# A hybrid decoder trunk on eight cores: a new memory map, own buffers for the FFN weights, weights in long runs, and one product moved from GpSimd to VectorE

## The chip, the cores and the metric

The kernel runs on one Trainium2 chip, on 8 cores. Each core holds one of the 8 prompt sequences and 16 of the 128 sample sequences, with a full copy of the weights in device memory; no core waits for another. The metric is device time in microseconds of the slowest core. Engines are called PE (TensorE), ACT (ScalarE), DVE (VectorE), POOL (GpSimd) and SP (SyncE, which issues transfers).

## What is computed

One layer, for 2048 prompt tokens and 64 sample tokens (16 sequences of 4) a core. Width 1024, FFN width 4096, 16 heads of 64.

```
h = RMSNorm(x) ; P = h @ w_in      # columns: GLU value | GLU gate | r | k | v | decay, iclr, gate lora | gate A | gate B
# A: conformer branch
u = P_val * sigmoid(P_gate) ; c = depthwise_conv31(u) ; A = silu(LayerNorm(c)) @ w_conv_out
# B: RWKV-7 branch, on the columns from r to the loras
p_mix = p_rw + (p_prev - p_rw) * shift_mu             # token shift: p_prev is the row before
decay = exp(-exp(w_log(l_dec))) ; a = sigmoid(iclr_base + l_iclr @ w_iclr_up) ; g = sigmoid(l_gate) @ w_gate_up
kk = normalised(k * k_k) ; k = k * (1 + (a - 1) * k_a)
for each token: s = s*decay - (s @ kk) (kk*a)' + v k' ; y = s @ r
B = ((group_norm(y) + bonus) * g) @ w_rwkv_out
# merge and FFN
m = (sigmoid(gA) * A + sigmoid(gB) * B) @ w_out
x = x + RMSNorm(m) ; x = x + RMSNorm(relu(RMSNorm(x) @ w_ff_up)**2 @ w_ff_down)
```

The new convolution, shift and RWKV states are outputs too.

## The kernel before

**Tiling.** Every core runs four passes of 512 prompt tokens. The first has 64 sample tokens besides, so it works on 576 columns (512 + 64) where the others have 512. Activations lie feature by feature: a tile is 128 features by the pass's columns, and 1024 features are eight such blocks, `kc` 0 to 7. Matrix products run in bf16 with sums in PSUM (eight banks); other intermediates are f32 or bf16.

**Stages of a pass.** Norm of x, transposed into `hT`; `lora` product; decays; `elem`, a loop over `kc` that makes the RWKV operands of a block in each step; `wkv`, the recurrence in chunks of 64 tokens; the samples (first pass only); group norm; `gateb`; `glu`; `gatea`; convolution and layer norm; `ro` and `co` (the output products of the two branches); `wout` (their gated sum times w_out), by token blocks of 128; residual; `up` and `down` of the FFN.

**Order.** Each engine has a program written by hand (`pe_program`, `act_program`, `dve_program`, `pool_program`, `sp_program`); it runs in order and waits on semaphores. `done("pool.ba", p, kc)` counts an instruction up, `on("pool.ba", p, kc)` is what another engine waits for.

**Weights.** POOL issues all large weight loads (`load`, L1499 to L1506); they cast f32 to bf16 on the way. Their target is one ring, `wball`, of six places of 4 KB a partition. A narrow load (256 output columns: `lora`, `proj`) is 0.5 MB of bf16 (1 MB of f32) and takes one place, but `lora` two; a wide one (512 columns) takes two places. `_weight_places` works out for each load whose place it takes; `load` waits for the last matmul that reads it, and everything behind on POOL waits too. The source is read as the matrices lie: a run of 1 KB (narrow) or 2 KB (wide) for each of 8 x 128 matrix rows. Around the merge POOL's program is: `ro`, `co` and the first `wout` load, then the eight sums `merged` (L1622), then in `ffn` the second `wout` load, the first `up` load, four residual sums `X1` (L1631), the other `up` and the `down` loads, and last `lora` and `proj` 0 to 2 of the next pass.

**A step of `elem`.** PE makes three products a block (k, r, v; L427). Each gets the token shift in two parts, called a mix. ACT (L847) writes (1 - mu) times the product to an f32 tile `a1`, and the last column of the product to `plast` for the next pass (L849). DVE adds mu times the product of the column before: one instruction for column 0, whose neighbour is `plast` of the pass before (L1161), one for the other 511 (L1162); in the first pass two more for the samples (L1167, L1168). Then DVE makes the running sum of log decays (`scan`, L1213), `kp` (k times its factor, L1220), `kn` (the normalised key, L1224), `Q` (kn times e, L1228), `rkb` (L1234) and the bonus (L1189). POOL makes `Kt` (L1520), `R` (L1524) and the product of key and a, `ba` = kn * wa (L1527). `Bt` = -ba * e (L1195, function `btilde`) is DVE's and stands in the next step, behind its first mix. The projection loads of later blocks are issued by POOL behind steps 1 and 3.

**Memory.** `gbuf` and `merged` are tensors of their own. Everything else that lives for a stage is laid out by a running counter in `SH` (`take`), with stages overlaid.

```python
            V.scalar_tensor_tensor(out=dst[:, 0:1], in0=plast[1 - p % 2][:, rc:rc + 1], scalar=mu(rc), in1=a[:, 0:1], op0=ALU.mult, op1=ALU.add)
            V.scalar_tensor_tensor(out=dst[:, 1:512], in0=pv[:, 0:511], scalar=mu(rc), in1=a[:, 1:512], op0=ALU.mult, op1=ALU.add).then_inc(*done("dve.mix", stage, p, i, oc, 0))
```

## Time and profile before

| | |
|---|---|
| median of 3 runs | 2346.31 us |
| lowest, highest | 2343.02, 2471.68 us |
| the profiled execution | 2337.76 us, its span 2336.7 us (core 3, the slowest) |
| PE busy | 75% of the span |
| DVE busy | 47% |
| ACT busy | 42% |
| POOL busy | 23% |

The span goes from the first to the last instruction of the slowest core. The profile is of one execution. Busy shares are averages over stages with different limits: what a change is worth in one stage is read from that stage's timeline and waits. The profile of the changed kernel will be that of another execution.

### The profile page before, as it was taken

What the parts mean: (1) busy time and instruction counts of PE and PEld (TensorE: products, weight loads), DVE (VectorE), ACT (ScalarE), POOL (GpSimd) and SP (SyncE); (2) the same over time, 40 slices, a digit from 0 to 9 for tenths busy, and PEclk for the clock granted to TensorE, in tenths of its full rate; (3) what the DMA queues carried; (4) which work ended last, traced back from release to release, by engine and by line L of the source; (5) the groups of instructions that cost most, each with busy time, mean ns of one, the idle gap of its engine ahead of it and who ended that gap; (6) DMA issues with size and microseconds to landing.
All of it is one profiled execution on the core that took longest, in us unless ns stands there. A gap on an engine that the chain in (4) does not pass through costs nothing.

```text
span 2336.7 us, 54152 instructions; the slowest of 8 cores (2312.1 to 2336.7 us)
## 1 busy us (share of the span) xinstructions
PE 1746.2 (75%) x21400; PEld 951.2 (41%) x21400; DVE 1101.4 (47%) x1679; ACT 971.8 (42%) x1954; POOL 543.1 (23%) x547
## 2 busy tenths in 40 slices
PE   2756656987798757598598766598599757598598
PEld 1336542543443346343243246343244236343243
DVE  2685526153422865525342776515342776525331
ACT  3745524332423646422342646423341746523231
POOL 2351231113101531112211431111311431111310
PEclk9878856997899879699799879699799879699799
DMA  7332043944888530093699630094599640194598
GB/s 145 42 49 37 4 99 83 157 121 73 156 131 164 69 57 4 2 173 64 113 163 167 101 63 4 2 157 80 96 159 154 87 74 5 42 146 89 83 131 143
DMA packets 235622, 215.42 MB, mean 92 GB/s; under 512 B 39472, under 2 KB 225968, under 8 KB 235343
## 3 DMA queue, kind: packets, MB, share of 16 engines
q0 software_dynamic: 179760, 154.61, 46.2%
q1 hardware_dynamic: 55615, 57.35, 8.4%
q8 instruction: 176, 2.88, 0.5%
q14 instruction: 71, 0.58, 0.1%
HBM read 341.87 MB, written 15.27 MB: 153 GB/s over the span
## 4 chain that ended last, share of the span: by engine, by line
PE 54%; DVE 14%; issue 11%; DMA 9%; ACT 9%; POOL 2%; SPq 0%; DVEq 0%; ACTq 0%; POOLq 0%
PE psall L427 16%; PE psall L807 10%; PE psall L783 9%; DMA wball<-w_in 4%; PE psall L740 4%; PE psall L526 2%; PE psall L506 2%; PE psall L477 2%; PE psall L766 2%; DMA wball<-w_out 1%; DMA wball<-w_up 1%; DVE SH L1425 1%; DMA xs<-x_p 1%; DVE SH L1213 1%; PE psall L490 1%
## 5 line engine op out<-in xcount | busy, mean ns | idle before, releaser
L427 PE MATMUL psall<-hT,wball 128*128 128x512 bf16 (+2 forms) x2320 | 457.2, 358 | 52.2 <-DMA wball<-w_in 48.5
L427 PEld LDWEIGHTS psall<-hT,wball 128*128 128x128 bf16 x2320 | 203.8, 101 | 297.6 <-issue 102.3
L783 PE MATMUL psall<-SH,wball 128*128 128x512 bf16 (+1 forms) x1280 | 238.2, 349 | 7.5 <-ACT SH L1094 5.4
L807 PE MATMUL psall<-wball,SH 128*128 128x512 bf16 (+1 forms) x1088 | 237.2, 379 | 0.0
L1263 DVE TENSOR_TENSOR SH<-psall,SH 128x512 bf16<-128x512 f32 x161 | 106.7, 688 | 151.5 <-ACT SH L926 136.9
L783 PEld LDWEIGHTS psall<-SH,wball 128*128 128x128 bf16 x1280 | 109.2, 99 | 132.4 <-issue 18.1
L807 PEld LDWEIGHTS psall<-wball,SH 128*128 128x128 bf16 (+1 forms) x1088 | 105.9, 99 | 130.3 <-issue 6.3
L1433 DVE TENSOR_TENSOR SH<-psall,SH 128x512 bf16<-128x512 f32 (+1 forms) x160 | 91.8, 594 | 133.3 <-ACT SH L1107 133.3
L427 PE MATMUL psall<-SH,wball 128*128 128x512 bf16 (+1 forms) x640 | 126.7, 362 | 23.9 <-ACT SH L1076 23.3
L1107 ACT ACTIVATE SH<-psall 128x512 f32<-128x512 f32 (+1 forms) x160 | 80.1, 522 | 142.1 <-PE psall L783 138.5
L506 PE MATMUL psall<-SH 64*64 64x64 bf16 x4128 | 105.6, 201 | 33.9 <-issue 27.8
L1506 POOL DMA_DIRECT2D wball<-w_in x84 | 74.6, 895 | 217.7 <-PE psall L427 159.1
L929 ACT CAST SH<-psall 128x512 bf16<-128x512 f32 x161 | 93.7, 605 | 67.7 <-PE psall L506 67.7
L740 PE MATMUL psall<-SH 128*64 128x512 bf16 x1024 | 117.8, 383 | 4.2 <-DMA SH<-SH 2.8
L1448 DVE TENSOR_TENSOR SH<-psall,gain 128x512 f32<-128x512 f32 (+1 forms) x34 | 23.4, 687 | 199.7 <-ACT SH L1128 199.7
L506 PEld LDWEIGHTS psall<-SH 64*64 64x64 bf16 x4128 | 93.7, 117 | 39.2 <-issue 38.0
L1128 ACT ACTIVATE SH<-psall 128x512 f32<-128x512 f32 (+1 forms) x34 | 20.3, 597 | 204.5 <-PE psall L807 204.5
L766 PE MATMUL psall<-wball,merged 128*128 128x512 bf16 (+1 forms) x272 | 78.5, 454 | 35.9 <-DMA wball<-w_out 32.6
L847 ACT ACTIVATE SH<-psall,pneg 128x512 f32<-128x512 f32 (+1 forms) x130 | 77.6, 615 | 65.2 <-PE psall L427 53.7
L427 PEld LDWEIGHTS psall<-SH,wball 128*128 128x128 bf16 x640 | 56.4, 102 | 93.4 <-issue 40.1
L1249 DVE TENSOR_TENSOR SH<-psall,cstb_sb 128x512 bf16<-128x512 f32 x132 | 84.7, 681 | 7.4 <-PE psall L477 6.5
L1161 DVE SCALAR_TENSOR_TENSOR SH<-plast,pcolt,SH 128x1 bf16<-128x1 f32 (+1 forms) x104 | 44.0, 423 | 91.9 <-ACT plast L849 90.9
(225 smaller groups left out, 3205.5 us busy)
## 6 DMA issues: line engine op xcount, KB each, us to landing
wball<-w_in POOLq DMA_DIRECT2D x32, 1024.0 KB, 11.9
wball<-w_up POOLq DMA_DIRECT2D x32, 1024.0 KB, 11.5
wball<-w_dn POOLq DMA_DIRECT2D x32, 1024.0 KB, 9.9
wball<-w_in POOLq DMA_DIRECT2D x52, 512.0 KB, 10.3
xs<-x_p SPq DMA_DIRECT2D x24, 512.0 KB, 10.2
SH<-SH SPq DMA_DIRECT2D x64, 135.5 KB, 3.0
gain<-gains SPq DMA_DIRECT2D x16, 512.0 KB, 6.8
wball<-w_ro POOLq DMA_DIRECT2D x8, 1024.0 KB, 10.1
```

The source lines that it names most:

```text
L427: m = P.matmul(psb[bs[si]][:, 0:c1 - c0], lhsT=w[:, k, oc * 128:(oc + 1) * 128], rhs=rhs[:, k, c0:c1], start=(k == 0), stop=(k == nk - 1))
L506: m = P.matmul(psb[k][hs, kc * 64:(kc + 1) * 64], lhsT=lhs[hs, kc, :], rhs=rhs[hs, kc, :], start=True, stop=True)
L740: m = P.matmul(psb[k][cq * 64:cq * 64 + 64, 0:512], lhsT=Dt[kc % 2][:, g * 2 + cq, :], rhs=U4[kc // 2 % 2][:, kc % 2, cq, 2 * g:2 * g + 51 ...
L766: m = P.matmul(psb[k][0:r, :], lhsT=merged[:, kc, b * 128:b * 128 + r], rhs=wt("wout", p, hf)[:, kc, :], start=(kc == 0), stop=(kc == KC - 1))
L783: m = P.matmul(psb[k][:, 0:c1 - c0], lhsT=w[:, kc, oc * 128:(oc + 1) * 128], rhs=h2T[:, kc, c0:c1], start=(kc == 0), stop=(kc == KC - 1))
L807: m = P.matmul(psb[ks[b]][0:r, :], lhsT=aT[:, fg * 8 + f, b * 128:b * 128 + r], rhs=w[:, f, :], start=(fg == 0 and f == 0), stop=(fg == 3 ...
L847: m = A.activation(out=dst[:, c0:c1], in_=pv[:, 0:c1 - c0], func=AF.Identity, scale=omu(rc))
L929: A.copy(out=AA[ci % 3][(lev + 1) % 2], in_=psb[BANK[("a2", p, ci, lev)]][:]).then_inc(*done("act.AA", p, ci, lev + 1))
L1107: A.activation(out=rtmp[oc % 2][:, c0:c1], in_=psb[BANK[("up", p, i, oc, si)]][:, 0:c1 - c0], func=AF.Relu).then_inc(*done("act.relu", p, ...
L1249: V.tensor_tensor(out=dst[ci % 4][:, k0:k0 + 4, :], in0=pv.rearrange("p (k q) -> p k q", k=4), in1=bc_mid(mk, 4), op=ALU.mult).then_inc(*d ...
L1263: V.tensor_tensor(out=zof(ci, lev), in0=zz, in1=zof(ci, lev - 1), op=ALU.add).then_inc(*done("dve.ZZ", p, ci, lev))
L1433: V.tensor_tensor(out=aT[:, i * 4 + oc, c0:c1], in0=psb[BANK[("up", p, i, oc, si)]][:, 0:c1 - c0], in1=rtmp[oc % 2][:, c0:c1], op=ALU.mult ...
```

## The change

It has six parts.

1. **Memory map.** The counter is replaced by byte offsets written out (`at`, `at3`, `several`) in an `SH` of 139264 bytes a partition; `Kt`, `Bt`, `GA`, `GB` and `merged` lie in it. `csq` and `cbf` become rings of three blocks, with waits for the statistics (`pe.ln`) of block `kc - 3`. The x buffers share their place with the convolution's input, so the first two x loads for the residual go behind the convolution, on SP.
2. **Own FFN buffers.** `up` and `down` no longer use the ring but four wide buffers `wx` (`load_ffn`): the first four loads wait for the last use of `co` 1, load t for the last use of load t - 4. `lora` and `proj` 0 to 2 of the next pass are issued in front of the last two `down` loads.
3. **`wout` 1** is issued behind the fourth of the eight `merged` sums instead of behind the eighth.
4. **Projection loads** in `elem` are issued behind steps 0 and 2.
5. **Weights in long runs.** The host lays each load out so that a partition reads one run of 8 KB (narrow) or 16 KB (wide).
6. **`elem`.** `ba` goes from POOL to DVE; `Bt` goes to the end of its own step. In the mix ACT writes mu times the product, shifted by one column, with a one-column copy from `plast` for column 0; DVE adds (1 - mu) times the product in one instruction of 512 columns. In the first pass the two small instructions for the samples go from DVE to ACT, and one of 64 columns is left on DVE.

```diff
+RING_STAGES = (("proj", 12, 1), ("gateb", 2, 2), ("glu", 4, 2), ("gatea", 2, 2), ("ro", 2, 2), ("co", 2, 2), ("wout", 2, 2))
+    cut = lambda W, c0, n: W[:, c0:c0 + n].reshape(8, 128, n).transpose(1, 0, 2).reshape(128, 8 * n)
...
+    wx = [at3(60416 + i * 8192, KC, 512, BF16) for i in range(4)]
...
                 if si == 0:
-                    m = A.copy(out=plast[p % 2][:, rc:rc + 1], in_=pv[:, 511:512])
+                    q.wait_ge(*(on("act.a1", stage, p - 1, i, oc, 0) if p else on("pool.init")))
+                    A.copy(out=dst[:, 0:1], in_=plast[1 - p % 2][:, rc:rc + 1])
+                    q.wait_ge(*on("pe.mm", stage, p, i, oc, si))
+                    A.activation(out=dst[:, 1:513], in_=pv[:, 0:512], func=AF.Identity, scale=mu(rc))
+                    m = A.activation(out=plast[p % 2][:, rc:rc + 1], in_=pv[:, 511:512], func=AF.Identity, scale=mu(rc))
...
-            V.scalar_tensor_tensor(out=dst[:, 0:1], in0=plast[1 - p % 2][:, rc:rc + 1], scalar=mu(rc), in1=a[:, 0:1], op0=ALU.mult, op1=ALU.add)
-            V.scalar_tensor_tensor(out=dst[:, 1:512], in0=pv[:, 0:511], scalar=mu(rc), in1=a[:, 1:512], op0=ALU.mult, op1=ALU.add).then_inc(*done("dve.mix", stage, p, i, oc, 0))
+            V.scalar_tensor_tensor(out=dst[:, 0:512], in0=pv[:, 0:512], scalar=omu(rc), in1=a[:, 0:512], op0=ALU.mult, op1=ALU.add).then_inc(*done("dve.mix", stage, p, i, oc, 0))
...
+                V.tensor_tensor(out=kn[s][:, 0:n], in0=kn[s][:, 0:n], in1=wa[:, kc, 0:n], op=ALU.mult).then_inc(*done("dve.el:ba", p, kc))
...
+        def load_ffn(p, t):
+            stage, i = ("up", t) if t < 8 else ("down", t - 8)
+            if t < 4:
+                q.wait_ge(*on(*last_use("co", p, 1)))
+            else:
+                q.wait_ge(*on(*last_use(*(("up", p, t - 4) if t < 12 else ("down", p, t - 12)))))
+            G.dma_start(out=wt(stage, p, i), in_=source(stage, i)).then_inc(*done(f"dma.wx{t % 4}", stage, p, i, by=16))
...
-                G.tensor_tensor(out=kn[s][:, 0:n], in0=kn[s][:, 0:n], in1=wa[:, kc, 0:n], op=ALU.mult).then_inc(*done("pool.ba", p, kc))
-                if kc % 2 == 1 and kc + 3 < KC:
+                if kc % 2 == 0 and kc + 4 < KC:
                     for k in range(3):
-                        load("proj", p, ((kc + 3) // 2) * 3 + k)
+                        load("proj", p, ((kc + 4) // 2) * 3 + k)
...
             for i in range(2):
+                if i == 1:
+                    load("wout", p, 1)
...
-            load("wout", p, 1)
-            load("up", p, 0)
+            for t in range(4):
+                load_ffn(p, t)
...
+            for t in range(4, 16):
+                load_ffn(p, t)
+                if t == 13 and p + 1 < NPASS:
+                    load("lora", p + 1, 0)
+                    for k in range(3):
+                        load("proj", p + 1, k)
...
+                if kc >= 3:
+                    q.wait_ge(*on("pe.ln", "mean", p, kc - 3))
+                V.tensor_copy(out=cbf[kc % 3][:, 0:n], in_=cT[:, kc, 0:n]).then_inc(*done("dve.cbf", p, kc))
...
-            if p == 0:
-                q.wait_ge(*on("pool.Snb", 6 + b))
-            else:
-                q.wait_ge(*on("dve.hb", p, 2 + b))
+            q.wait_ge(*on("pool.uext", p))
             E.dma_start(out=xs[b][:], in_=xsrc(p, b)).then_inc(*done(f"dma.x{b}", "wout", p, b, by=16))
```

One step of `elem` on DVE in the second pass, from the scan on. The names ahead of the arrow are tensors, and since nearly all lie in `SH`, the lines tell them apart: L1213 scan, L1161 and L1162 a mix, L1195 Bt, L1220 kp, L1224 kn, L1228 Q, L1234 rkb, L1189 bonus. Before:

```order
L1213 SCALAR_TENSOR_TENSOR SH<-cstb_sb,SH 128x512
L1161 SCALAR_TENSOR_TENSOR SH<-plast0,pcolt,SH 128x1
L1162 SCALAR_TENSOR_TENSOR SH<-psall,pcolt,SH 128x511
L1195 SCALAR_TENSOR_TENSOR merged<-SH 128x512
L1220 TENSOR_TENSOR SH<-SH 128x512
L1161 SCALAR_TENSOR_TENSOR SH<-plast0,pcolt,SH 128x1
L1162 SCALAR_TENSOR_TENSOR SH<-psall,pcolt,SH 128x511
L1224 SCALAR_TENSOR_TENSOR SH<-SH,pcolt 128x512
L1161 SCALAR_TENSOR_TENSOR SH<-plast0,pcolt,SH 128x1
L1162 SCALAR_TENSOR_TENSOR SH<-psall,pcolt,SH 128x511
L1228 TENSOR_TENSOR SH<-SH 128x8x64
L1234 SCALAR_TENSOR_TENSOR SH<-SH,pcolt 128x512
```

The same step on DVE of the changed kernel, in its own line numbers: L1203 scan, L1165 a mix, L1208 kp, L1212 kn, L1216 Q, L1221 ba, L1225 rkb, L1228 Bt, L1190 bonus.

```order
L1203 SCALAR_TENSOR_TENSOR SH<-cstb_sb,SH 128x512
L1165 SCALAR_TENSOR_TENSOR SH<-psall,pneg,SH 128x512
L1208 TENSOR_TENSOR SH<-SH 128x512
L1165 SCALAR_TENSOR_TENSOR SH<-psall,pneg,SH 128x512
L1212 SCALAR_TENSOR_TENSOR SH<-SH,pcolt 128x512
L1165 SCALAR_TENSOR_TENSOR SH<-psall,pneg,SH 128x512
L1216 TENSOR_TENSOR SH<-SH 128x8x64
L1221 TENSOR_TENSOR SH<-SH 128x512
L1225 SCALAR_TENSOR_TENSOR SH<-SH,pcolt 128x512
L1228 SCALAR_TENSOR_TENSOR SH<-SH 128x512
L1190 TENSOR_TENSOR SH<-psall,SH 128x512
```

The three one-column rows are gone, ba has come in behind Q, and Bt has moved from ahead of kp, where it served the step before, to the end of its own step.

POOL around the merge in the second pass, before. L1614 is the last part of the layer norm, L1622 the `merged` sums, L1631 the residual sums.

```order
L1614 TENSOR_TENSOR SH<-SH 128x512 x4
L1506 DMA wball<-w_co 128x8x512
L1506 DMA wball<-w_out 128x8x512
L1622 TENSOR_TENSOR merged<-merged,SH 128x512 x8
L1506 DMA wball<-w_out 128x8x512
L1506 DMA wball<-w_up 128x8x512
L1631 TENSOR_TENSOR SH<-xs,SH 128x1024 x2
L1631 TENSOR_TENSOR SH<-SH 128x1024 x2
L1506 DMA wball<-w_up 128x8x512 x7
```

And in the changed kernel, where L1625 are the `merged` sums, L1500 the ring's loads, L1509 the FFN's and L1634 the residual sums:

```order
L1615 TENSOR_TENSOR SH<-SH 128x512 x4
L1500 DMA wball<-w_wide 128x4096 x2
L1625 TENSOR_TENSOR SH<-SH 128x512 x4
L1500 DMA wball<-w_wide 128x4096
L1625 TENSOR_TENSOR SH<-SH 128x512 x4
L1509 DMA SH<-w_wide 128x4096 x4
L1634 TENSOR_TENSOR SH<-xu,SH 128x1024 x2
L1634 TENSOR_TENSOR SH<-SH 128x1024 x2
L1509 DMA SH<-w_wide 128x4096 x10
L1500 DMA wball<-w_narrow 128x8x256
L1500 DMA wball<-w_narrow 128x2048 x3
L1509 DMA SH<-w_wide 128x4096 x2
```

The second `wout` load has moved up by four sums, four FFN loads stand where one stood ahead of the residual sums, and the next pass's narrow loads stand ahead of the last two wide ones.

## Rows read from the trace of the kernel before

**Rows 1.** The page: the span, and the weight queue (packets, MB, share of 16 engines).

```profile
span 2336.7 us, 54152 instructions; the slowest of 8 cores (2312.1 to 2336.7 us)
...
q0 software_dynamic: 179760, 154.61, 46.2%
```

**Rows 2.** The waits: who waits <- for what: total us, times, longest us.

```profile
PE psall L427 <- DMA wball<-w_in: 48.5, 11, 6.8
...
PE psall L766 <- DMA wball<-w_out: 32.6, 4, 8.5
```

**Rows 3.** Group list, PE: out<-in, shapes, count | busy us, mean ns | idle before, releasers.

```profile
L783 PE MATMUL psall<-SH,wball 128*128 128x512 bf16 (+1 forms) x1280 | 238.2, 349 | 7.5 <-ACT SH L1094 5.4 <-DMA wball<-w_up 2.0
```

**Rows 4.** PE timeline, second pass, `wout`: start, us, line, count, [idle before <-releaser].

```profile
1091.67 16.89 PE L427 MATMUL psall<-SH,wball 128*128 128x512 bf16 x64 [5.72 <-ACT SH L1076]
1108.39 1.67 PE L766 MATMUL psall<-wball,merged 128*128 128x512 bf16 x7
1110.86 0.38 PE L766 MATMUL psall<-wball,merged 128*128 128x512 bf16 x1 [0.80 <-POOL merged L1622]
1119.24 11.57 PE L766 MATMUL psall<-wball,merged 128*128 128x512 bf16 x40 [8.00 <-DMA wball<-w_out]
1134.43 0.61 PE L772 MATMUL psall<-cstb_sb,SH 128*128 128x128 bf16 x8 [3.61 <-DVE SH L1425]
```

**Rows 5.** POOL timeline, the same stretch.

```profile
1102.66 1.15 POOL L1622 TENSOR_TENSOR merged<-merged,SH 128x512 bf16<-128x512 bf16 x1 [0.57 <-DVE SH L1351]
...
1109.57 1.15 POOL L1622 TENSOR_TENSOR merged<-merged,SH 128x512 bf16<-128x512 bf16 x1 [0.58 <-DVE SH L1351]
1110.66 0.91 POOL L1506 DMA_DIRECT2D wball<-w_out  x1
```

**Rows 6.** PE timeline, where the second and the fourth pass start.

```profile
736.21 3.63 PE L427 MATMUL psall<-hT,wball 128*128 128x512 bf16 x16
...
758.35 5.30 PE L427 MATMUL psall<-hT,wball 128*128 128x512 bf16 x16 [2.55 <-DMA wball<-w_in]
...
1803.67 3.62 PE L427 MATMUL psall<-hT,wball 128*128 128x512 bf16 x16
```

**Rows 7.** DVE timeline, scans of `elem` in passes one, two and four.

```profile
130.93 1.82 DVE L1213 TENSOR_TENSOR_SCAN SH<-cstb_sb,SH 128x576 f32<-128x576 bf16 x1
...
143.50 1.82 DVE L1213 TENSOR_TENSOR_SCAN SH<-cstb_sb,SH 128x576 f32<-128x576 bf16 x1
...
153.69 1.81 DVE L1213 TENSOR_TENSOR_SCAN SH<-cstb_sb,SH 128x576 f32<-128x576 bf16 x1
...
762.39 1.21 DVE L1213 TENSOR_TENSOR_SCAN SH<-cstb_sb,SH 128x512 f32<-128x512 bf16 x1
...
828.25 1.68 DVE L1213 TENSOR_TENSOR_SCAN SH<-cstb_sb,SH 128x512 f32<-128x512 bf16 x1
...
1826.56 1.21 DVE L1213 TENSOR_TENSOR_SCAN SH<-cstb_sb,SH 128x512 f32<-128x512 bf16 x1
```

**Rows 8.** DVE timeline, rows of one step of `elem` in the second pass.

```profile
819.14 1.68 DVE L1213 TENSOR_TENSOR_SCAN SH<-cstb_sb,SH 128x512 f32<-128x512 bf16 x1
820.75 0.19 DVE L1161 SCALAR_TENSOR_TENSOR SH<-plast,pcolt,SH 128x1 bf16<-128x1 f32 x1
...
821.51 0.67 DVE L1195 SCALAR_TENSOR_TENSOR merged<-SH 128x512 bf16<-128x512 f32 x1
...
824.07 0.75 DVE L1224 SCALAR_TENSOR_TENSOR SH<-SH,pcolt 128x512 f32<-128x512 bf16 x1 [0.34 <-ACT SH L911]
824.74 1.08 DVE L1161 SCALAR_TENSOR_TENSOR SH<-plast,pcolt,SH 128x1 bf16<-128x1 f32 x1
```

**Rows 9.** POOL timeline, the same step: R and the product ba.

```profile
824.16 1.63 POOL L1524 TENSOR_TENSOR SH<-SH 128x512 bf16<-128x512 bf16 x1
827.21 1.64 POOL L1527 TENSOR_TENSOR SH<-SH 128x512 f32<-128x512 f32 x1 [1.42 <-DVE SH L1228]
```

309 lines of the change are left out of this document (139 added, 170 removed).

## The prediction

> **What bounds the kernel now.** I read the page first: a span of 2336.7 us, and in it a weight queue whose packets take 46.2% of the DMA engines' time [rows 1]. The stages of a pass follow one another through TensorE (PE), so what counts is what PE waits for, stage by stage. The list of waits gives the two groups in which PE stands still for a weight transfer: 48.5 us in the projections (11 waits) and 32.6 us in the output product `wout` (4 waits, one a pass, longest 8.5) [rows 2]; the group list adds 2.0 in the FFN's up product [rows 3]. The timeline of PE in the second pass shows the `wout` wait: 7 matmuls in 1.67 us at the end of stage `co`, one more, then 8.00 us of nothing until the second half of w_out lands, then 40 matmuls in 11.57 us, 0.29 us each against 0.24 before the gap [rows 4]. GpSimd (POOL) issued that load only at 1110.66, behind the last of its eight `merged` sums [rows 5]. After it PE waits for VectorE's normalisation, not for weights (last row of [rows 4]), so an earlier `wout` moves the whole tail of the pass.
>
> The timelines around the pass boundaries show the second group's share there: the second pass reaches its first scan 26.2 us after its first matmul, that of the lora product (736.21 to 762.39), the fourth in 22.9 us (1803.67 to 1826.56), because PE waits 2.55 us for projection weights in the second and then runs 16 matmuls in 5.30 us [rows 6, 7]. In stage `elem` the step from scan to scan is paced by VectorE and ScalarE together, 9.11 us undisturbed (819.14 to 828.25), 9.41 us on average over the seven steps of the second pass [rows 7, 8]; in the first pass a step is 10.19 us (143.50 to 153.69), but 12.57 (130.93 to 143.50) where PE waited for weights [rows 7].
>
> **The change, part by part.**
>
> *wout 1 issued inside the sums.* The load now stands behind the fourth `merged` sum, which ends at 1103.8 (1102.66 + 1.15) [rows 5]. Its buffer was last read by the first half of `co`; the 64 matmuls of `co` take 16.89 us from 1091.67, and even if the first half ran at the slow clock it is over near 1102 [rows 4]. So it is issued 6.9 us sooner. From issue to PE's resumption it was 8.6 us (1119.24 - 1110.66); the same 8.6 from 1103.8 gives 1112.4. PE wants the weights at 1111.2 (1110.86 + 0.38), so 1.2 us of wait is left of 8.0: 6.8 saved. Without the gap PE should keep the level that it has at 1108.39: 40 x (0.29 - 0.24) = 1.9 us more. 8.7 us a pass, 35 in four. Bounds: 5 a pass if the transfer takes 2 us longer and the clock falls anyway; 9.9 if it is hidden wholly. POOL's issue (0.91) delays the fifth sum by the part that does not fit its pause of 0.58; a sum takes 1.15 of each 1.73 us, so POOL catches up one sum later. Then it issues four FFN loads in a row where it issued two, done near 1114.3; its next work, the residual sums, waits for PE's resumed product and VectorE behind it, so this is hidden.
>
> *Own FFN buffers, and the next pass's weights during `down`.* The `lora` load and projections 0 to 2 no longer wait for the last `down` tiles; they are issued with six of eight `down` tiles still to run. The stall at the start of the second and third passes goes: 26.2 - 22.9 = 3.3 us, and about as much in the third; 7 us. In the first pass the loads stand at the start as before, in the fourth none was late. Four slots in place of three also take away the 2.0 us in `up` [rows 3]. Cover: the two last `down` loads are now queued behind four narrow ones; they have three tiles of PE's work for it.
>
> *Projection loads one step sooner.* The loads of the next pair stand behind POOL's first step, 10 us earlier. In the first pass this takes away two excesses of 12.57 - 10.19 = 2.4 us, 4.8 us. In the later passes VectorE hides all but half a microsecond of each wait; that is in the average of 9.41.
>
> *Runs of 8 and 16 KB.* The weight queue's 46.2% is spent on 179760 packets [rows 1]. No row shows a packet of this size. The same bytes in an eighth of the packets can't need more time on the engine unless the long packets stand in the way of SP's transfers (a rival below). I count 1 us of gain, at the start of the kernel where nothing covers a landing, in a range from 5 of gain to 18 of loss.
>
> *Product of key and a (ba) on VectorE, and Bt behind it.* POOL loses 32 products of 1.64 us [rows 9]; VectorE gains 32, which I price with Bt, the nearest row, at 0.67 [rows 8]. Bt itself was done while VectorE waited for ScalarE's exponentials, ahead of the normalised key kn; now both stand behind kn, on the part that nothing covers: 2 x 0.67, + 1.3 us a step. Against that: the scan took 1.68 us beside POOL's product and 1.21 without it (828.25, 762.39) [rows 7, 9], 0.5 back. The one-column instruction of each shift mix (L1161) is gone. Alone it takes 0.19; at 824.74 it took 1.08 while POOL's R product (824.16, 1.63) ran [rows 8, 9]. The mix that is left has one operand in PSUM and need not wait: 1.0 us back, of which the next product of two SBUF tiles may lose 0.35 to the rest of R. ScalarE has one more one-column copy in each mix; the nearest row is VectorE's of one column, 0.19 [rows 8], and half of it may stand ahead of kn. Sum: 9.11 + 1.3 - 0.5 - 1.0 + 0.35 + 0.1 = 9.4 us. If POOL's R starts ahead of kn instead of behind it (824.16 and 824.07 [rows 8, 9]), kn waits a further half microsecond: 9.8. Between 9.0 and 9.8; I take 9.4, no change on the average of 9.41. Range over 21 steps: - 8 to + 8. The last step of each pass ends with Bt, which waited for POOL's 1.64 us: 1 us saved, 4 in all. First pass: VectorE's step of 10.19 gets the 1.3 and loses 0.3 to 0.8 of small instructions and stalls; 10.7 to 11.2, that is + 5 over seven steps, against the 4.8 above: 0, with the range 4 either way.
>
> A mix of one column that takes five times as long as it does alone was most likely blocked, not slowed: at 824.74 it started with R running and ended with it (824.16 + 1.63 = 825.79). The Trainium skill (SBUF — State Buffer, the section SBUF: two separate sides) has the same as a rule: a VectorE instruction with two SBUF inputs and a GpSimd one that reads SBUF exclude each other for the whole instruction, whichever starts first. Read strictly, it lets every product that comes to VectorE be blocked by the two that POOL keeps; what that would cost here is the last rival.
>
> *No cost:* the rings of three for csq and cbf (what they wait for, the statistics of three blocks earlier, stands ahead of the block's convolution on PE), and the x loads behind the convolution (first read by the residual sums behind `wout`, three stages later). If that cover were gone, a wait would be one transfer, about 9 us a pass by the 8.6 above.
>
> **Sum.** - 35 (wout) - 7 (pass starts) - 2 (up) - 4 (last steps) + 0 (steps) - 1 (start) = - 49 us. The profiled execution took 2337.8 us (span 2336.7, [rows 1]); it becomes 2289. The median of the runs shown, 2346.3, lies 8.5 us above it; on that scale 2297.
>
> **Rivals.**
> 1. Steps of `elem` at 9.8 and 11.2 us: + 8 and + 4 on the sum. For it: R and kn are nearly tied. Against: L1161 goes. 2297 + 12 = 2309, 2305 to 2313.
> 2. The `wout` load lands 2 to 3 us later, or the clock falls in what gap is left: 5 us a pass instead of 8.7, 15 less. For it: a transfer that shares the engines takes longer than one alone. Against: in that stretch POOL issues nothing else. 2312.
> 3. Long packets hold back SP's transfers, above all the x blocks of the next pass during `up` and `down`. A wide load fills the engines for 7.3 us (46.2% of 2336.7 us for 154.61 MB [rows 1], 1.05 MB a load); half of that covered, 3 us for two blocks in three passes: 18 us, 2315. For it: the engines are busy there. Against: the first norm of the next pass has `down`'s last tiles as cover.
> 4. Slower: the exclusion between POOL and VectorE decides. Without the steps the gain is 49 us over 28 steps, so it turns at 1.75 us more a step, 11.1 us. POOL keeps two products a step of up to 1.63 us [rows 9]; if both block VectorE nearly whole, 2.6 us a step, it is 73 - 49 = + 24: 2370. Against: the mixes and the bonus, with an operand in PSUM, can run beside POOL's work, and one block a step is what the rows show now.
>
> **How the numbers follow.** Forecast 0.60, rivals 0.15, 0.12, 0.08 and 0.05. The forecast's own range is 2283 to 2309 (steps - 8 to + 8, first pass 4 either way, the rest small). 8 in 10 with the nearer ends of rivals 1 to 3: 2280 to 2326. About 2% (47 us, so 2299) is what a measurement of this kernel can tell from no change. The forecast lies 2 us beyond it: some three quarters of its chance and a little of the rivals' is faster, 0.50; rival 4 is slower, 0.05; the rest 0.45.
>
> **What would show it.** Right: PE's wait for w_out at about 1 us a pass, and 40 matmuls in under 10.5 us; projections of the first three steps of a pass without a wait for DMA; first scan 23 us after the first matmul in the second and third passes; a step of 9.0 to 9.8 us with a scan of 1.2. Wrong: a step above 10; ScalarE waiting for x in `up`; a wait of PE for SH<-w_wide in `up` or `down`.

## The result, and the profile after

| | before | after |
|---|---|---|
| median of 4 runs | 2346.99 us | 2324.43 us |
| lowest | 2343.02 | 2319.67 |
| profiled execution | 2337.76 | 2321.66 |

The ratio is 0.9903, with a 95% interval of 0.9879 to 0.9927: 1% faster, some 23 us. Forecast were 2297 us and 2%, and the time lies in the forecast's case "within 2%". Some executions on eight cores fall into a slower state with a lower granted clock (2471.68 us before, 2396.86 after), and the ratios here and below compare the others alone.

The page of the changed kernel shows, for [rows 1], the span and the weight queue:

```profile
span 2320.6 us, 54100 instructions; the slowest of 8 cores (2299.9 to 2320.6 us)
...
q0 software_dynamic: 29232, 154.61, 38.7%
```

A sixth of the packets carries the same bytes, and the queue's share of the engines' time falls from 46.2% to 38.7% (the prediction had an eighth of the packets). To see where the time went I cut each pass at the same places of PE's and DVE's timelines, on all eight cores, and took the mean over the cores (the sum of four passes, us). All tables of stages below are made in this way.

| stretch | before | after | difference | forecast |
|---|---|---|---|---|
| first matmul of a pass to first scan | 103.6 | 100.1 | -3.4 | -7 |
| `elem`, first scan to last scan | 272.5 | 285.6 | +13.1 | 0 |
| last scan to `wkv` | 40.5 | 37.0 | -3.5 | -4 |
| `wkv` and samples | 553.2 | 557.8 | +4.6 | 0 |
| convolution | 144.8 | 148.2 | +3.4 | 0 |
| `wout`, first matmul to first `up` | 192.2 | 160.7 | -31.5 | -35 |
| `up` | 242.2 | 240.6 | -1.6 | -2 |
| `down` | 237.2 | 242.3 | +5.1 | 0 |
| everything | 2318.1 | 2303.8 | -14.3 | -49 |

The stages left out of the table are the gates, the group norm and the output products. Each column is one execution: the mean of the cores fell by 14.3 us, the slowest core of the same two executions by 16, the medians by 23.

The terms of gain mostly came, 40 us in all. What took more than half of them back are three losses where the forecast had none: `elem`, `down` and the convolution, 21.6 us. The +4.6 of `wkv` is not among them: no part of the change touches the order of that stage, and in the twelve kernels run below it lay between 552.0 and 558.5 in no order that follows an edit. A difference of 5 us between two kernels' whole times can come from there alone.

**`wout`.** PE's timeline in the second pass, which answers to [rows 4], and POOL's, which answers to [rows 5]:

```profile
1107.29 1.67 PE L761 MATMUL psall<-wball,SH 128*128 128x512 bf16 x7
1109.76 0.38 PE L761 MATMUL psall<-wball,SH 128*128 128x512 bf16 x1 [0.80 <-POOL SH L1625]
1113.97 11.21 PE L761 MATMUL psall<-wball,SH 128*128 128x512 bf16 x39 [3.84 <-DMA wball<-w_wide]
```

```profile
1102.65 0.56 POOL L1500 DMA_DIRECT2D wball<-w_wide  x1
...
1109.56 2.15 POOL L1509 DMA_DIRECT2D SH<-w_wide  x4
```

The wait is 3.84 us where it was 8.00; 1.2 were forecast. The load took 11.3 us from issue to PE's resumption (1113.97 - 1102.65), against 8.6 before. This is one of the long ones: over eight cores and passes two to four it took 8.4 to 11.5 us, 9.8 on the mean, against 8.8 before, and the wait left was 2.3 on the mean. Four FFN loads are issued at 1109.56, ahead of its landing. The table by stretches of 4 us (PE, PEld, DVE, ACT and POOL busy; then granted clock, DMA share, GB/s) shows the engines and the clock, and the line below it the same load in the kernel before, from 3.3 us behind its issue:

```profile
1106.00:1110.00 4.00, 3.20 (x15) 1.27 (x13) 1.29 (x2) 0.00 (x0) 2.85 (x4) 1.00 0.91 154
1110.00:1114.00 4.00, 0.16 (x2) 0.06 (x2) 0.00 (x0) 0.69 (x2) 1.71 (x4) 0.76 1.01 160
1114.00:1118.00 4.00, 4.00 (x10) 1.40 (x11) 0.00 (x0) 0.36 (x1) 0.00 (x0) 0.50 1.03 166
```

```profile
1114.00:1119.00 5.00, 0.00 (x0) 0.00 (x0) 0.00 (x0) 0.00 (x0) 0.00 (x0) 0.57 1.23 205
```

The load moves at 154 GB/s already in the stretch at whose very end the four are issued, where it moved at 205 before. PE, idle for 4 us, resumes at a granted clock of 0.50, the 1.2 GHz level: 39 matmuls in 11.21 us, 0.29 each, as in [rows 4]. In the first pass no wait is left, and 40 take 9.15 us, 0.23 each.

**`down`.** PE and POOL at the end of the second pass. Here stands a wait that the kernel before did not have:

```profile
1208.31 41.60 PE L802 MATMUL psall<-SH 128*128 128x512 bf16 x188
1252.21 15.55 PE L802 MATMUL psall<-SH 128*128 128x512 bf16 x63 [2.29 <-DMA SH<-w_wide]
```

```profile
1223.35 2.50 POOL L1500 DMA_DIRECT2D wball<-w_narrow  x4
1229.86 0.54 POOL L1509 DMA_DIRECT2D SH<-w_wide  x1 [4.01 <-PE psall L802]
1237.04 0.53 POOL L1509 DMA_DIRECT2D SH<-w_wide  x1 [6.64 <-PE psall L802]
```

The last `down` load is issued at 1237.04 and is there at 1252.21, 15.2 us later; behind it PE takes 0.25 us a matmul where it took 0.22. The four narrow loads stand two issues ahead of it.

**`elem`.** One step on DVE in the second pass, which answers to [rows 8], and POOL's two products in it, which answer to [rows 9] (L1203 scan, L1212 kn, L1216 Q, L1221 ba, L1228 Bt; L1527 is R):

```profile
786.20 1.22 DVE L1203 TENSOR_TENSOR_SCAN SH<-cstb_sb,SH 128x512 f32<-128x512 bf16 x1
...
789.63 0.75 DVE L1165 SCALAR_TENSOR_TENSOR SH<-psall,pneg,SH 128x512 bf16<-128x512 f32 x1 [0.98 <-ACT plast L845]
790.84 1.07 DVE L1212 SCALAR_TENSOR_TENSOR SH<-SH,pcolt 128x512 f32<-128x512 bf16 x1 [0.46 <-ACT SH L912]
791.84 0.74 DVE L1165 SCALAR_TENSOR_TENSOR SH<-psall,pneg,SH 128x512 bf16<-128x512 f32 x1
792.50 0.68 DVE L1216 TENSOR_TENSOR SH<-SH 128x512 bf16<-128x512 f32 x1
793.28 0.69 DVE L1221 TENSOR_TENSOR SH<-SH 128x512 f32<-128x512 f32 x1
...
794.55 0.69 DVE L1228 SCALAR_TENSOR_TENSOR SH<-SH 128x512 bf16<-128x512 f32 x1
...
795.75 1.22 DVE L1203 TENSOR_TENSOR_SCAN SH<-cstb_sb,SH 128x512 f32<-128x512 bf16 x1
```

```profile
789.01 1.27 POOL L1523 TENSOR_TENSOR SH<-SH 128x512 bf16<-128x512 f32 x1
790.25 1.11 POOL L1527 TENSOR_TENSOR SH<-SH 128x512 bf16<-128x512 bf16 x1
```

The scan is 1.22 us, as forecast, and the step 9.55. Ahead of kn DVE now waits twice for ACT, 0.98 and 0.46 us: Bt used to stand in the first of these gaps. R now starts ahead of kn, and kn takes 1.07 where it took 0.75. The first step of a pass is longer by more, 10.4 us where it was 9.0 on most cores (12.7 for 10.4 in the first pass). In the first pass a further step is 11.6 us (10.7 to 11.2 forecast). It idles in the same two places:

```profile
105.10 0.75 DVE L1165 SCALAR_TENSOR_TENSOR SH<-psall,pneg,SH 128x512 bf16<-128x512 f32 x1 [0.92 <-ACT plast L845]
...
106.84 1.14 DVE L1212 SCALAR_TENSOR_TENSOR SH<-SH,pcolt 128x576 f32<-128x576 bf16 x1 [0.79 <-ACT SH L912]
```

**Convolution.** In the first pass only, the third block waits for its shifted copies, which SP issues, 5.58 us where it was 2.81. First PE, in the kernel before and in the changed one, then SP's queue in the changed one:

```profile
472.78 5.33 PE L740 MATMUL psall<-SH 128*64 128x512 bf16 x32 [2.81 <-DMA SH<-SH]
```

```profile
478.86 6.17 PE L736 MATMUL psall<-SH 128*64 128x512 bf16 x32 [5.58 <-DMA SH<-xu]
```

```profile
461.50 4.27 SPq L1720 DMA_DIRECT2D SH<-SH  x4
466.29 4.16 SPq L1712 DMA_DIRECT2D SH<-xu  x4
```

### The profile page after: what moved, and what is told of

The parts are those of the page before. It is cut to its first block, busy times and chain, and to the rows that moved or that the text cites. A ratio compares the mean times of both kernels' runs of the same rounds, so it can differ in the third digit from the quotient of the medians.

```text
span 2320.6 us, 54100 instructions; the slowest of 8 cores (2299.9 to 2320.6 us)
## 1 busy us (share of the span) xinstructions
PE 1734.2 (75%) x21262; PEld 954.0 (41%) x21400; DVE 1077.3 (46%) x1581; ACT 992.7 (43%) x2084; POOL 412.2 (18%) x515
## 3 DMA queue, kind: packets, MB, share of 16 engines
q0 software_dynamic: 29232, 154.61, 38.7%
## 4 chain that ended last, share of the span: by engine, by line
PE 50%; DVE 16%; issue 13%; ACT 11%; DMA 6%; POOL 1%; DVEq 1%; SPq 1%; another core or an unknown queue 0%; ACTq 0%; POOLq 0%
PE psall L423 13%; PE psall L778 9%; PE psall L802 8%; PE psall L736 4%; PE psall L522 2%; DMA SH<-w_wide 2%; PE psall L502 2%; PE psall L473 2%; DMA xu<-x_p 2%; DVE SH L1203 1%; PE psall L761 1%; DMA wball<-w_wide 1%; DVE SH L1212 1%; DVE SH L1425 1%; PE psall L486 1%
## 5 line engine op out<-in xcount | busy, mean ns | idle before, releaser
L802 PE MATMUL psall<-SH 128*128 128x512 bf16 (+1 forms) x1067 | 237.7, 381 | 5.8 <-DMA SH<-w_wide 4.4
L778 PE MATMUL psall<-SH 128*128 128x512 bf16 (+1 forms) x1251 | 234.0, 346 | 8.3 <-ACT SH L1098 7.0
L778 PEld LDWEIGHTS psall<-SH 128*128 128x128 bf16 x1280 | 109.1, 99 | 129.4 <-issue 14.8
L802 PEld LDWEIGHTS psall<-SH 128*128 128x128 bf16 (+1 forms) x1088 | 106.1, 99 | 136.4 <-issue 13.8
L423 PE MATMUL psall<-SH,wball 128*128 128x512 bf16 (+1 forms) x626 | 122.6, 356 | 24.7 <-ACT SH L1080 22.8
L1165 DVE SCALAR_TENSOR_TENSOR SH<-psall,pneg,SH 128x512 bf16<-128x512 f32 (+1 forms) x104 | 77.2, 742 | 103.7 <-ACT plast L845 103.0
L447 PE MATMUL psall<-SH,cstb_sb 128*128 128x512 bf16 x80 | 28.5, 391 | 114.7 <-ACT SH L895 75.3
L1509 POOL DMA_DIRECT2D SH<-w_wide x64 | 34.3, 539 | 368.2 <-PE psall L778 265.6
L423 PEld LDWEIGHTS psall<-SH,wball 128*128 128x128 bf16 x640 | 55.7, 101 | 90.8 <-issue 35.7
L522 PE MATMUL psall<-SH 64*64 64x128 bf16 x1536 | 70.7, 235 | 23.8 <-issue 10.0
## 6 DMA issues: line engine op xcount, KB each, us to landing
SH<-w_wide POOLq DMA_DIRECT2D x64, 1024.0 KB, 10.5
SH<-xu SPq DMA_DIRECT2D x64, 135.5 KB, 4.8
```

The source lines that it names most:

```text
L423: m = P.matmul(psb[bs[si]][:, 0:c1 - c0], lhsT=w[:, k, oc * 128:(oc + 1) * 128], rhs=rhs[:, k, c0:c1], start=(k == 0), stop=(k == nk - 1))
L522: m = P.matmul(both[hs, kc, :], lhsT=A_[hs, kc, :], rhs=NZ[ci % 4][lev % 2][hs, kc, :], start=True, stop=True)
L778: m = P.matmul(psb[k][:, 0:c1 - c0], lhsT=w[:, kc, oc * 128:(oc + 1) * 128], rhs=h2T[:, kc, c0:c1], start=(kc == 0), stop=(kc == KC - 1))
L802: m = P.matmul(psb[ks[b]][0:r, :], lhsT=aT[:, fg * 8 + f, b * 128:b * 128 + r], rhs=w[:, f, :], start=(fg == 0 and f == 0), stop=(fg == 3 ...
L1165: V.scalar_tensor_tensor(out=dst[:, 0:512], in0=pv[:, 0:512], scalar=omu(rc), in1=a[:, 0:512], op0=ALU.mult, op1=ALU.add).then_inc(*done(" ...
```

## The experiments

Ratios are to the kernel before, run on the same chip in the same call. The theory was that three things take back the gain, each caused by one part of the change: part 6 in `elem`, the place of the narrow loads in `down`, and the long runs in the first convolution. The rivals were that the losses come from the memory map or the loads' new places, and that the gain is the long runs' and not the moved `wout` load's.

### One part alone, or one part undone

**`wout` moved alone.**

```diff
# the kernel before
             for i in range(2):
+                if i == 1:
+                    load("wout", p, 1)
...
-            load("wout", p, 1)
             load("up", p, 0)
```

> The kernel before with one part of the change alone: the second wout load is issued behind the fourth merged sum. Theory (this part alone carries the gain at wout, 31.5 us in the changed kernel, and needs neither the memory map nor the long runs): wout to up 39 to 41 us in passes two to four and 41 in the first, -28 to -32, 2315. Rival (the load in short runs lands later, or the FFN's first loads behind it are late in turn): -15 to -20, 2327.

Ratio 0.9859 (0.9768 to 0.9951). `wout` to `up` fell from 192.2 to 165.1 us, 27.1 less (28 to 32 expected), and nothing else moved by more than 2.3. One moved line in the old kernel gives about as much as the whole change; the two intervals overlap. Its profiled execution has a span of 2304.2 us. Here only one `up` load follows the `wout` load, 6.9 us behind it, and yet from its issue to PE's resumption it took 10.5 us on the mean of passes two to four (9.3 to 11.9).

**`wout` put back in the changed kernel.**

```diff
# the changed kernel
-                if i == 1:
-                    load("wout", p, 1)
...
+            load("wout", p, 1)
             for t in range(4):
                 load_ffn(p, t)
```

> The changed kernel with the second wout load back behind the eighth merged sum; all else as changed. With this load moved alone in the kernel before, wout to up lost 27.1 us over four passes, in the changed kernel 31.5. Theory (the move is the cause in both, the rest is the transfer's landing): PE's wait for w_out is back at 7 to 9 us a pass and wout to up at 190 us in four passes, +28 to +31 us: 2353. Rival (long runs land sooner or the ring without FFN loads frees the place earlier, and would have taken part of the wait away anyway): waits of 4 to 6 us, +15 to +20: 2342.

Ratio 1.0021 (0.9997 to 1.0044), median 2348.65 us. `wout` to `up` is back at 192.5 us; the list of waits has the old wait, as in [rows 2], and the timeline the old gap:

```profile
PE psall L761 <- DMA wball<-w_wide: 39.7, 4, 10.6
```

```profile
1122.36 10.78 PE L761 MATMUL psall<-wball,SH 128*128 128x512 bf16 x40 [9.45 <-DMA wball<-w_wide]
```

So the moved load is the whole gain: all the other parts together give nothing on balance. With the four FFN loads issued right behind it, the load took 9.2 us to PE's resumption, less than where they follow 6.9 us later.

**Short runs.** The weights are read from the matrices as before.

```diff
# the changed kernel
-    w_narrow = dram("w_narrow", [13, 128, 8 * 256]); w_wide = dram("w_wide", [30, 128, 8 * 512])
+    w_in = dram("w_in", [D, NIN]); w_co = dram("w_co", [D, D]); w_ro = dram("w_ro", [D, D]); w_out = dram("w_out", [D, D])
...
-            G.dma_start(out=dst, in_=source(stage, i))
+            G.dma_start(out=dst, in_=source[stage](i))
```

> The changed kernel with the weights read from the matrices as before (runs of 1 and 2 KB a partition row instead of 8 and 16 KB), everything else as changed. Theory (the layout moves little; it is not where the gain of the change is from): time within 5 us of the changed kernel's 2324, weight queue back at about 180000 packets and 46% of the engines' time; the wait of the first pass's convolution for its shifted copies (5.6 us in the changed kernel, 2.8 before) goes back to about 3 us, and PE's waits for w_out stay at 1 to 4 us a pass, so first convolution -3, wout up to +5. Rival A (long runs carry the wout gain): w_out waits of 5 us and more a pass come back, 2335 to 2345. Rival B (long runs hold back the small transfers everywhere): 2315 or less.

Ratio 0.9936 (0.9905 to 0.9967), median 2329.93: some 5 to 8 us slower than the changed kernel, with intervals that overlap; the stages tell more. `wout` is the same to a tenth (160.7). `down` takes 253.4 us against 242.3, its waits growing to between 4.1 and 9.5 us in each of the second and third passes, which I had not expected; the first convolution takes 44.5 against 47.0. So the long runs have both signs. They are worth 11 us in `down`, and they cost 2.5 in the first convolution, where SP's copies run beside weight loads. The page's issues show the copies' median over the whole program (KB each, us from issue to landing), first with long runs, then with short ones:

```profile
SH<-xu SPq DMA_DIRECT2D x64, 135.5 KB, 4.8
```

```profile
SH<-xu SPq DMA_DIRECT2D x64, 135.5 KB, 3.2
```

In the other kernels with long runs this median lies between 3.7 and 4.9.

**Projection loads one step sooner, alone.**

```diff
# the kernel before
-                if kc % 2 == 1 and kc + 3 < KC:
+                if kc % 2 == 0 and kc + 4 < KC:
                     for k in range(3):
-                        load("proj", p, ((kc + 3) // 2) * 3 + k)
+                        load("proj", p, ((kc + 4) // 2) * 3 + k)
```

> The kernel before with one part of the change alone: the projection loads in elem stand behind steps 0 and 2 instead of 1 and 3. Theory (this is worth more than the 4.8 us forecast, since it also takes the waits for weights out of the later passes, where the average step was 9.33 against 9.11 undisturbed): first pass's elem 71 to 72 us (was 75.0), the others 64.0 to 64.5 (were 65.8), -8 to -10 us, 2335. Rival (the later passes' waits were hidden): -4 us, only the first pass.

Ratio 0.9989 (0.9948 to 1.0031): not to be told from no change. `elem` is 5.1 us shorter, 2.8 in the first pass and 0.8 in each other. I had expected 8 to 10. The steps of one core in the second pass are 9.02, 10.55, 9.12, 9.12, 9.11, 9.12, 9.12 us: all waits for weights are gone, but the second step is 1.0 longer than before (9.56); no run shows why.

### What in `elem` costs

**All of part 6 undone.**

```diff
# the changed kernel: ba
-                V.tensor_tensor(out=kn[s][:, 0:n], in0=kn[s][:, 0:n], in1=wa[:, kc, 0:n], op=ALU.mult).then_inc(*done("dve.el:ba", p, kc))
+                G.tensor_tensor(out=kn[s][:, 0:n], in0=kn[s][:, 0:n], in1=wa[:, kc, 0:n], op=ALU.mult).then_inc(*done("pool.ba", p, kc))
...
# Bt in the next step, behind its first mix
+                if kc > 0:
+                    btilde(p, kc - 1)
...
# the mix on DVE; ACT's part is shown with the mix undone, below
-            V.scalar_tensor_tensor(out=dst[:, 0:512], in0=pv[:, 0:512], scalar=omu(rc), in1=a[:, 0:512], op0=ALU.mult, op1=ALU.add).then_inc(*done("dve.mix", stage, p, i, oc, 0))
+            V.scalar_tensor_tensor(out=dst[:, 0:1], in0=plast[1 - p % 2][:, rc:rc + 1], scalar=mu(rc), in1=a[:, 0:1], op0=ALU.mult, op1=ALU.add)
+            V.scalar_tensor_tensor(out=dst[:, 1:512], in0=pv[:, 0:511], scalar=mu(rc), in1=a[:, 1:512], op0=ALU.mult, op1=ALU.add).then_inc(*done("dve.mix", stage, p, i, oc, 0))
```

> The changed kernel with all of part 6 undone: ba on POOL, Bt in the next step, the old mix with its one-column instruction; memory map, buffers, layout and all load positions as changed. Theory (part 6 costs 13 us, 7.5 of them in the first pass): steps 10.2 and 9.1 to 9.3 us, scan to scan over elem 71 to 73 us in the first pass and 64 to 65.5 in the others, -14 to -20 us with about +4 for the last steps: 2310. Rival (the longer steps come from the loads' new places or the memory map, not from part 6): steps stay at 11.6 and 9.5, 2324.

Ratio 0.98 (0.9763 to 0.9836), median 2297.81. `elem` takes 260.6 us, 25.0 less than in the changed kernel (14 to 20 expected); the last steps give back 2.3. Part 6 is the largest loss, and it costs some 23 us, not 13: the 13.1 of the table above are what is left of it once the loads' new places and the rest have shortened `elem` by 11.9. The sooner loads account for 5.1 of these (the run above); 0.16 us a step and 0.2 in the first pass come from a shorter product ba and scan, on which more stands below.

**The three edits of part 6 apart.** The mix alone undone; ba and Bt undone with the new mix kept; and only Bt put back into the next step.

```diff
# mix undone: the two lines of the mix as above, and on ACT
-                    A.activation(out=dst[:, 1:513], in_=pv[:, 0:512], func=AF.Identity, scale=mu(rc))
+                m = A.activation(out=dst[:, c0:c1], in_=pv[:, 0:c1 - c0], func=AF.Identity, scale=omu(rc))
```

> The changed kernel with only the mix undone (ACT writes (1 - mu) times the product and the last column, DVE adds the shifted part in instructions of 1 and 511 columns); ba and Bt stay on DVE behind Q. Theory (moving ba and Bt behind kn is what lengthens the step, and the new mix pays part of it back by taking the one-column instruction out of R's way): steps of 9.8 to 10.2 us in passes two to four and 11.8 to 12.2 in the first, 2330 to 2340. Rival (the new mix is the loss: its two one-column instructions on ACT stand on the path from the scan to kn): steps of 9.3 and 11.0, 2312 to 2318.

```diff
# ba and Bt undone: the first two pieces of the diff with all of part 6 undone, without the third
```

> The changed kernel with ba back on POOL and Bt back in the next step, but with the new mix kept: beside the kernel with all of part 6 undone (steps of 8.95 and 10.0 us) it gives the price of the new mix alone. Theory (the new mix costs on ACT's path: two one-column instructions, 0.2 us more ahead of kn, and DVE is not filled by them): steps of 9.0 to 9.2 us in passes two to four, 9.9 to 10.3 in the first, 2298 to 2305. Rival (the new mix gains, since its one-column instruction on DVE is out of R's way): steps of 8.6 to 8.8, 2292.

```diff
# only Bt moved back: its line leaves the step's end, and
+                if kc > 0:
+                    btilde(p, kc - 1)
```

> The changed kernel with only Bt moved back into the next step (behind the first mix, where DVE waits for ACT); ba stays on DVE, the new mix stays. Theory (what costs is that both products stand behind kn, 0.6 us each; Bt is covered in its old place): steps of 8.9 to 9.1 us and 10.9 to 11.1 in the first pass, elem 16 us shorter than in the changed kernel, less 2 us at the last steps: 2310. Rival (what costs is ba on DVE itself, or kn's wait for POOL's R, wherever Bt stands): steps stay at 9.4 or more, 2322.

A step is the commonest distance of two scans on one core; the first two steps of a pass differ from it.

| changed kernel, with | step, passes 2 to 4 | step, first pass | `elem`, us | ratio to before |
|---|---|---|---|---|
| old mix, ba on POOL, Bt next step | 8.95 | 10.00 | 260.6 | 0.98 (0.9763 to 0.9836) |
| new mix, ba on POOL, Bt next step | 8.85 | 9.75 | 257.6 | 0.9816 (0.975 to 0.9883) |
| new mix, ba on DVE, Bt next step | 9.35 | 10.34 | 271.6 | 0.9832 (0.9763 to 0.9902) |
| new mix, ba on DVE, Bt at the end | 9.54 | 11.60 | 285.6 | 0.9903 (0.9879 to 0.9927) |
| old mix, ba on DVE, Bt at the end | 9.67 | 11.86 | 289.3 | 0.9886 (0.9832 to 0.994) |

Read downwards: the new mix gains 0.1 us a step (0.25 in the first pass), ba on DVE costs 0.5 (0.6), Bt behind it 0.2 (1.26). I had expected the opposite sign for the mix with ba on POOL, 8.9 to 9.1 with Bt moved back, and 9.8 to 10.2 with the old mix beside ba on DVE; all three missed. The ratios of neighbouring rows overlap; their steps don't.

The new mix gains only 0.1 because it changes the order of kn and R. kn (DVE, then POOL's R) with all of part 6 undone:

```profile
783.17 0.75 DVE L1222 SCALAR_TENSOR_TENSOR SH<-SH,pcolt 128x512 f32<-128x512 bf16 x1 [0.34 <-ACT SH L906]
```

```profile
783.27 1.63 POOL L1527 TENSOR_TENSOR SH<-SH 128x512 bf16<-128x512 bf16 x1
```

And with the new mix alone:

```profile
784.53 1.47 DVE L1225 SCALAR_TENSOR_TENSOR SH<-SH,pcolt 128x512 f32<-128x512 bf16 x1 [0.46 <-ACT SH L912]
```

```profile
784.33 1.12 POOL L1530 TENSOR_TENSOR SH<-SH 128x512 bf16<-128x512 bf16 x1
```

With the old mix R starts 0.10 us behind kn, R takes 1.63, and the mix's one-column instruction behind kn waits. With the new mix R starts 0.20 ahead of kn, R takes 1.12, and kn waits instead. From the scan's start to kn's it is 4.93 us instead of 4.76; on ACT, kn's factor (L912) starts 2.01 us behind the step's second exponential (L905) in the changed kernel, and 1.83 behind it where the old mix stands. The mix saves its wait of 0.9 us, and kn gives 0.7 of it back.

Why Bt costs only 0.2 is seen at kn too, and why ba costs 0.5 and not its 0.69 at the scan. With only Bt moved back, DVE and POOL in the second pass have:

```profile
784.07 1.47 DVE L1225 SCALAR_TENSOR_TENSOR SH<-SH,pcolt 128x512 f32<-128x512 bf16 x1 [0.46 <-ACT SH L912]
```

```profile
783.87 1.12 POOL L1533 TENSOR_TENSOR SH<-SH 128x512 bf16<-128x512 bf16 x1
```

R (POOL) starts 0.20 us ahead of kn (DVE) and ends at 784.99; kn ends at 785.54, 0.55 later, though it takes 0.75 alone. In the changed kernel DVE idles longer ahead of kn, so R starts 0.59 ahead, and kn takes 1.07: what Bt costs is partly paid back there. And the scan, with no ba on POOL beside it, takes 1.22 instead of 1.51 (in these kernels) or 1.68 ([rows 7]). In both cases it is ba's end that sets the scan's: in the kernel before ba ends at 828.85 and the scan at 829.93 ([rows 7, 9]), with all of part 6 undone at 787.79 and 788.87, 1.08 us apart each time.

### Repairs, and a version that beats both

**Narrow loads behind the last `down` loads.**

```diff
# the changed kernel
                 load_ffn(p, t)
-                if t == 13 and p + 1 < NPASS:
-                    load("lora", p + 1, 0)
-                    for k in range(3):
-                        load("proj", p + 1, k)
+            if p + 1 < NPASS:
+                load("lora", p + 1, 0)
+                for k in range(3):
+                    load("proj", p + 1, k)
```

> The changed kernel with the lora and first projection loads of the next pass issued behind the last two down loads instead of in front of them. Theory (the two last down tiles wait because four narrow loads were put ahead of them): PE's waits for the down weights of 2 to 3 us in the second and third pass go, down lasts 55.4 us in each of passes two to four (it was 58.4, 57.5, 55.4), first scan still 23.2 us after the first matmul, -5 us: 2319. Rival (the narrow loads then come too late): the pass starts go back to 25 us, nothing is won, 2324.

Ratio 0.9852 (0.9796 to 0.9909), median 2310.12, 14 us below the changed kernel's where 5 were expected; `down` gives 5.1 of them and `wkv`, which the edit does not touch, 4.9. `down` takes 237.2 us, the value of the kernel before to the tenth, and the pass starts stay at 23.2 us. PE's row for `down` in the second pass has no gap left:

```profile
1189.66 54.55 PE L802 MATMUL psall<-SH 128*128 128x512 bf16 x252
```

The order of the loads was the whole wait. In this place they are not late either.

**Both repairs together.**

```diff
# the changed kernel
# new mix, ba on POOL, Bt in the next step, and the narrow loads behind the last down loads
```

> A version that should beat both kernels: the changed kernel with ba on POOL and Bt in the next step (new mix kept), and the next pass's narrow loads behind the last down loads. The two repairs were run apart. Theory (they add up): down 55.4 us in passes two to four, steps of 8.85 and 9.75 us, 5 to 7 us below the kernel with the first repair alone (2294): 2286 to 2290. Rival (with shorter steps the loads of the pass start come too late, or the down wait moves elsewhere): 2292 or more.

Ratio 0.9837 (0.9803 to 0.9872). The stages add up as expected (`elem` 257.4, `down` 237.2; sum of the stages 2270.9 against 2303.8), but the time of the slowest core was 2289.51 to 2304.84 and so not clearly below that of the first repair alone; the median of 2298.11 missed the 2286 to 2290 expected.

**The convolution's copies sooner.**

```diff
# the version with both repairs; SP. prompt(k2) and sample(k2) issue the copies of blocks 2 * k2 and 2 * k2 + 1
-            for k2 in range(4):
+            def prompt(k2):
...
+            def sample(k2):
...
+            prompt(0)
+            for k2 in range(4):
+                if k2 < 3:
+                    prompt(k2 + 1) if k2 == 0 or p > 0 else None
                 if p == 0:
...
+                    sample(k2)
+                    if 1 <= k2 < 3:
+                        prompt(k2 + 1)
```

So in the first pass the second pair of prompt copies goes ahead of the samples' first pair.

> The version before, and SP issues the second pair of shifted copies for the convolution (prompt rows of blocks 2 and 3) ahead of the samples' first pair, which waits for the history. Theory (in the first pass the convolution waits for the second pair because SP issues it late, behind a wait, and it then shares the engines with two weight loads): the wait of 3 to 6 us goes, the first convolution takes 43 to 44 us instead of 47 to 48, -4 us. Rival (the samples' copies, now later, are waited for instead): no gain.

The first convolution takes 43.1 us (47.7 without the edit). There is no ratio for this kernel; its lowest time is 2281.19 us. On its slowest core PE waits up to 6.7 us for the samples' copies, as the rival had it; the other cores gain. With the short runs' 44.5 this says that the order of SP's issues and the long runs both make the copies late, and either cure takes most of what the stage lost.

**R behind kn.**

```diff
# the version before; POOL
+                q.wait_ge(*on("dve.el:kn", p, kc))
                 G.tensor_tensor(out=QR[:, kc, 0:8, 64:128], in0=c64(Rx[s][:, 0:512]), in1=E[s][:, :, 1:65], op=ALU.mult).then_inc(*done("pool.R", p, kc))
```

> The version before, and POOL's R waits for kn, so that it can't start just ahead of it. Without R kn takes 0.75 us, with R started 0.2 us ahead of it 1.47. Theory (a DVE instruction with two SBUF inputs waits for the whole of a POOL product that began before it): kn 0.75 again, Q then runs into the rest of R and takes 1.0 to 1.1 instead of 0.68, the step is 0.3 to 0.4 us shorter, 8.5, -8 us over elem. Rival (they share the port, and kn's length is its share): kn stays above 1 us beside any part of R, step 8.85. Rival (R's delay makes something wait that needs it): steps longer.

Ratio 0.9773 (0.9751 to 0.9796), median 2284.89: the lowest ratio of all, and clearly below the changed kernel's, though its interval overlaps those of the two runs with ba on POOL and all else as changed. kn, the mix behind it and Q on DVE, and R on POOL:

```profile
776.76 0.75 DVE L1225 SCALAR_TENSOR_TENSOR SH<-SH,pcolt 128x512 f32<-128x512 bf16 x1 [0.46 <-ACT SH L912]
777.58 0.75 DVE L1165 SCALAR_TENSOR_TENSOR SH<-psall,pneg,SH 128x512 bf16<-128x512 f32 x1
778.25 1.08 DVE L1229 TENSOR_TENSOR SH<-SH 128x512 bf16<-128x512 f32 x1
```

```profile
777.66 1.12 POOL L1531 TENSOR_TENSOR SH<-SH 128x512 bf16<-128x512 bf16 x1 [1.06 <-DVE SH L1225]
```

kn is 0.75 again. The mix, with an operand in PSUM, runs beside R in its full 0.75. Q, with both operands in SBUF, takes 1.08 and ends at 779.33, again 0.55 us after R's end (778.78). The Trainium skill (SBUF — State Buffer, the section SBUF: two separate sides) says that of such a pair the one that starts first holds the ports for its whole instruction; these rows agree: R keeps its 1.12 beside kn or Q, and what it blocks ends 0.55 us after it in both cases, where a share of the ports would have lengthened both. A step is 8.69 us instead of 8.85, half of what I expected; in the first pass it is 10.04 instead of 9.75, so that `elem` as a whole gains only 0.5 us. The rest of the lower ratio is the convolution's repair and scatter.

## Why the prediction was right or wrong

- **`wout`, right in mechanism, 10% too large.** 35 forecast, 31.5 measured. Of these, 26.2 are the wait itself (27.2 forecast) and 5.3 the rest of the stage, where 7.6 were forecast for the clock. The first term that missed is "the same 8.6 from 1103.8 gives 1112.4": in passes two to four the load took 9.8 us on the mean and left 2.3 of wait instead of 1.2. Why is open. The four FFN loads behind it, costed as POOL's time alone, are not shown to be the cause: with a single `up` load behind it took 10.5, and with the four right behind it 9.2. The second is "1.9 us more", counted for all passes (40 x 0.05 is 2.0, to be exact): it came in the first pass, and behind it in five of the 24 cases of eight cores and three passes, after waits of 0.9 to 1.7 us, where the forty matmuls took 8.8 us; in the other 19 the granted clock fell as before. Rival 2 had the later landing right but its size too low (5 us a pass, 7.9 measured). Both runs on this part show that it is the whole gain.
- **`elem`, wrong; this is the largest miss.** Forecast was a step of 9.4 against an average of 9.41, so no change; measured were 13.1 us more. Three terms failed. First, "The mix that is left has one operand in PSUM and need not wait: 1.0 us back", less 0.35: the mix indeed no longer waits, but R now starts ahead of kn, and kn waits, 1.07 to 1.47 us where it took 0.75. The mix gives back 0.1. The prediction had named this case ("kn waits a further half microsecond: 9.8") and not chosen it. The other terms of the step held: ba and Bt less the shorter scan cost 0.7 (0.8 forecast). So part 6 costs 0.6 a step beside 8.95, and the step is 9.54 where 9.36 was added up from 9.11. Second, the sum took every step for the undisturbed one. The first of a pass went from 9.0 to 10.4 us, some 4 of the 5.6 us that `elem` lost in passes two to four, and no term stood for it. Third, the first pass: I took "0.3 to 0.8 of small instructions and stalls" off the 1.3, but there Bt and the two small products behind it had stood ahead of kn, in time that is now spent waiting for ACT (0.92 and 0.79 us): + 1.4 a step on the 10.2, not + 0.5 to 1.0. Rival 1 had nearly the size (+ 12 on the sum, 13.1 measured) and named the tie of R and kn, which did go that way; its steps of 9.8 and 11.2 were 9.54 and 11.6, so the size is in part luck.
- **Projection loads, near in size by luck.** "In the later passes VectorE hides all but half a microsecond of each wait; that is in the average of 9.41" is true, but then the step to compare with is the undisturbed one. The sooner loads alone give 2.8 us in the first pass (4.8 forecast) and 0.8 in each of the others (none counted), 5.1 in all.
- **"They have three tiles of PE's work for it", wrong.** The cover of the last `down` loads was too short: + 5.1 us, shown by the run that puts the narrow loads behind them. The last load took 15.2 us from issue to use. "A wait of PE for SH<-w_wide" in `down` was among the signs of being wrong.
- **Pass starts.** 3.4 us instead of 7. The stall went as said, to 23.2 us in each pass. The size was read from the slowest core; in the profiled executions its two starts gained 3.0 and 3.8, on the mean of the eight cores 1.8 and 1.9.
- **Long runs.** "I count 1 us of gain" at the start of the kernel, in a range from 5 to - 18. The first matmul of the first pass came 0.1 us sooner. Long runs are worth 11 us in `down` within the changed kernel and cost 2.5 in the first convolution. Rival 3's mechanism (long packets hold back SP's transfers) is there, with another victim: not the x blocks but the convolution's copies.
- **Right as forecast:** the last steps (- 3.5 for - 4), the waits in `up` (- 1.6 for - 2), the scan of 1.2 us, no wait for projection weights, and no loss by the rings of three.
- **Rival 4 (slower by exclusion)** did not come: of POOL's two products only R reaches a DVE instruction, with 0.3 to 0.7 us.
- **Open:** ba on POOL took 1.64 us in the kernel before and 1.47 in the changed kernel with part 6 undone, and carried the scan's end with it. The memory map differs between them, but no run changed it alone. Nor is it shown why the `wout` load takes longer when it is issued earlier, or why the first step of a pass grew most.
